# First loads in another order, transposes one slot earlier, and four blocks of z and g moved

**Trace summary.** One profiled execution on the slowest core, in us unless ns is written; L12 is line 12 of the kernel. 1 busy time (PEld: TensorE's weight loads), 2 busy tenths in 40 slices (PEclk: granted clock), 3 DMA queues, 4 the chain that ended last, 5 costly groups with the idle time before them and its releaser, 6 DMA issues.

```text
span 1485.3 us, 25359 instructions; the slowest of 8 cores (1466.0 to 1485.3 us)
## 1 busy us (share of the span) xinstructions
PE 1366.9 (92%) x7789; PEld 722.8 (49%) x7789; DVE 866.2 (58%) x1606; ACT 544.8 (37%) x1270; POOL 388.7 (26%) x519
## 2 busy tenths in 40 slices
PE   1899999999789999998989988989999999999994
PEld 0344444344346566665445433444444555665663
DVE  0343454547458767776855665766577554454655
ACT  2401011568343233335656562243423432103024
POOL 0300000201224344443611333445344220000002
PEclk9999999999889999999999998999999999999997
DMA  7845534466768856564466854756574343544613
GB/s 170 210 75 78 87 57 70 73 157 152 165 138 194 216 127 125 119 129 88 90 146 167 181 99 83 143 122 130 104 154 84 61 71 55 110 78 82 119 40 128
DMA packets 107938, 173.62 MB, mean 117 GB/s; under 512 B 26376, under 2 KB 63264, under 8 KB 107808
## 3 DMA queue, kind: packets, MB, share of 16 engines
q0 software_dynamic: 26784, 86.16, 37.1%
q1 hardware_dynamic: 81024, 85.84, 18.8%
HBM read 219.95 MB, written 38.16 MB: 174 GB/s over the span
## 4 chain that ended last, share of the span: by engine, by line
PE 74%; DVE 8%; DMA 6%; issue 5%; ACT 5%; POOL 1%; SPq 1%; DVEq 0%; ACTq 0%; POOLq 0%
PE pd L882 71%; PE pr L882 2%; DVE b_xn L1393 2%; DMA b_x<-xT 2%; DMA zg_t<-b_buf 1%; DVE b_buf L1393 1%; ACT b_buf L1135 1%; DMA b_mixed<-st_ssd 1%; ACT L1135 1%; DVE b_x L1393 1%; DMA xc_t<-b_buf 1%; DVE b_xdt L1390 1%; DVE b_xdtw L1390 1%; DMA qkb_t<-b_buf 1%; ACT b_rstd L1135 1%
## 5 line engine op out<-in xcount | busy, mean ns | idle before, releaser
L882 PE MATMUL pd<-b_xn,b_ring 128*128 128x384 bf16 (+2 forms) x4040 | 786.8, 354 | 48.8 <-DVE b_xn L1393 18.7
L882 PEld LDWEIGHTS pd<-b_xn,b_ring 128*128 128x128 bf16 (+1 forms) x4040 | 396.5, 99 | 414.3 <-issue 87.7
L1135 ACT ACTIVATE b_buf<-pd 128x384 f32<-128x384 f32 (+1 forms) x274 | 147.3, 540 | 532.0 <-PE pd L882 491.1
L882 PE MATMUL pd<-b_gT,b_ring 128*128 128x384 bf16 (+2 forms) x1800 | 336.1, 344 | 5.7 <-DVE b_x L1393 4.5
L1393 DVE SCALAR_TENSOR_TENSOR b_buf<-b_buf,pd 128x384 f32<-128x384 f32 (+1 forms) x220 | 133.4, 607 | 301.0 <-ACT b_buf L1135 300.8
L1660 POOL DMA_DIRECT2D b_ring<-wst x186 | 104.4, 562 | 655.5 <-PE pd L882 612.1
L882 PEld LDWEIGHTS pd<-b_gT,b_ring 128*128 128x128 bf16 x1800 | 173.2, 98 | 153.1 <-issue 9.5
L1393 DVE SCALAR_TENSOR_TENSOR b_x<-pd,b_x 128x384 f32<-128x384 f32 (+2 forms) x328 | 191.0, 596 | 76.4 <-PE pd L882 75.6
L1390 DVE TENSOR_TENSOR b_gT<-b_buf,pd 128x384 bf16<-128x384 f32 (+1 forms) x220 | 133.7, 608 | 54.0 <-PE pd L882 40.8
L1393 DVE SCALAR_TENSOR_TENSOR b_xn<-b_x,b_pv,b_rstd 128x384 bf16<-128x384 f32 (+1 forms) x85 | 74.8, 911 | 35.4 <-ACT b_rstd L1135 35.3
L882 PE MATMUL pd<-b_ring,b_xn 128*128 128x512 bf16 x408 | 95.0, 381 | 0.5 <-DVE b_x L1393 0.5
(11 more groups left out here) (146 smaller groups left out, 1077.0 us busy)
## 6 DMA issues: line engine op xcount, KB each, us to landing
b_ring<-wst POOLq DMA_DIRECT2D x120, 512.0 KB, 7.1
b_ring<-wst POOLq DMA_DIRECT2D x32, 384.0 KB, 5.2
b_ring<-wst POOLq DMA_DIRECT2D x32, 320.0 KB, 4.8
zg_t<-b_buf SPq DMA_DIRECT2D x34, 256.0 KB, 4.0
b_bca<-acum_t SPq DMA_DIRECT2D x17, 512.0 KB, 7.5
b_qkb<-qkb_t SPq DMA_DIRECT2D x17, 384.0 KB, 6.4
b_x<-xT SPq DMA_DIRECT2D x3, 1536.0 KB, 15.5
b_xc<-xc_t SPq DMA_DIRECT2D x17, 256.0 KB, 4.2
```

The lines of the kernel that those rows point to most:

```text
L882: return e.matmul(out, lhsT=lhsT, rhs=rhs, start=start, stop=stop)
L1135: return e.activation(out=out, in_=in_, func=func, **kw)
```

**Old kernel.**

- median of 3 runs: 1490.25 us (1488.53 to 1491.7)
- the profiled execution's own time: 1486.8 us
- its span on the slowest core (all: 1466.0 to 1485.3): 1485.3 us
- TensorE matmul (PE) busy: 1366.9 us, 92%
- VectorE (DVE): 866.2 us, 58%
- ScalarE (ACT): 544.8 us, 37%
- GpSimd (POOL): 388.7 us, 26%
- PE busy, 0 to 60 us: 24.6 us
- PE busy, 375 to 450 us: 59.9 us, granted clock 0.93, 0.80, 0.86 in its three thirds
- PE busy, 900 to 1150 us: 231.2 us

**Task.**

```python
def _swiglu(x, w_up, w_down):
    gate, up = jnp.split(x @ w_up, 2, axis=-1)
    return (jax.nn.silu(gate) * up) @ w_down

def _mixer(h, ...):
    z, xbc, dt, q, k, v, g, gk_lr = _split(h @ w_in, SSD_SPLITS + GLA_SPLITS)
    # SSD: causal conv of width 4 on xbc, silu, a scan with carried state, then rms(y * silu(z))
    # GLA: a scan over q, k, v with a decay from gk_lr, then rms(o) * silu(g)
    ...
    return mixed @ w_out, new_states

x = x + 0.5 * _swiglu(_rms(x, g_ffn1), w_ffn1_in, w_ffn1_out)
x = x + mixer(_rms(x, g_mix))
x = x + 0.5 * _swiglu(_rms(x, g_ffn2), w_ffn2_in, w_ffn2_out)
y = _rms(x, g_final)
```

**Patch.** It has three parts. At the start, the GpSimd queue puts only four weight loads ahead of its other work (six before), the fifth and sixth come behind the first norm's N2; the second weight load waits for the sixth block of the first x tile instead of the last; the second x tile is issued when the first has landed instead of when the second weight has; and a small parameter load is the first one on the queue. At the end of half 0's projections, eight blocks of z and g used to stand around the norm of half 1's first tile; now only those of chunks 4 and 5 do, and those of chunks 6 and 7 (z6, z7, g6, g7) are spread between the first four FA units of half 1, in the order FA0 z6 FA1 z7 FA2 g6 FA3 g7, with N2 units of the next tile between. The first loads of the recurrence and the first three sample states follow them, a load of the recurrence waits for the stores of its own chunk's z, g or v and not for those of the half, and the sample slots begin three slots later. In half 1's recurrence a chunk's transposes into `mixed` (`mix`) stand in slot 9 and not in slot 10.

```diff
@@ -263,6 +263,11 @@
     return tile_by_tile(lambda ti: [("WO", h, dc, ti) for dc in range(8)], last, range(NTILE[h]))
 
 
+
+LATER = [("TM", 0, w, c) for w in "zg" for c in (6, 7)]
+FIRST_LOADS = [("LD" + w, 0) for w in ("a", "qkb", "xc", "v", "z", "g")] + [("LS", q) for q in range(3)]
+
+
 def proj_units(h, norms, nxt):
 
 
@@ -283,8 +288,8 @@
 
     xb = [(cc, ti) for cc in range(8) for ti in range(nt)]
     zg = [("TM", h, w, c) for w in "zg" for c in CHUNKS[h]]
-    late = [u for u in zg if nxt and u[3] >= 4]
-    other = [("QK", h, b, ti) for b in (2, 3) for ti in range(nt)] + [u for u in zg if u not in late]
+    late = [u for u in zg if nxt and 4 <= u[3] < 6]
+    other = [("QK", h, b, ti) for b in (2, 3) for ti in range(nt)] + [u for u in zg if u not in late and u not in LATER]
     done = 0
     n = len(xb)
     for k in range(n + 3):
@@ -314,8 +319,7 @@
             late = late[1:]
     if not nxt:
         return out
-    loads = [("LD" + w, 0) for w in ("a", "qkb", "xc", "v", "z", "g")] + [("LS", q) for q in range(3)]
-    return out + nxt[2:10] + late[:2] + nxt[11:] + late[2:] + loads
+    return out + nxt[2:6] + late[:1] + nxt[6:10] + nxt[11:] + late[1:]
 
 
 def sample_slots():
@@ -338,12 +342,12 @@
         return [("LD" + w, nxt)] if nxt is not None else []
     return [[("R", p), ("gq1", p)], [("seg", p), ("gq2", p)], [("xs", p), ("gt", p), ("scm", p)] + ld("qkb") + ld("a"), [("xd", p)],
             [("y", p)], [("att", p), ("tz", p)] + ld("xc"), [("om", p), ("ssq", p), ("o4a", p)] + ld("z"),
-            [("mty", p), ("o4b", p)] + ld("v"), [("mtg", p)] + ld("g")] + ([[]] if p in CHUNKS[1] else []) + [[("mix", p)]]
+            [("mty", p), ("o4b", p)] + ld("v"), [("mtg", p)] + ld("g")] + [[("mix", p)]]
 
 
 def rec_slots(h, offset):
 
-    slots = [[], [], [], []] + sample_slots() if h == 0 else [[]]
+    slots = [[]] * 7 + sample_slots() if h == 0 else [[]]
     ps = [p for p in CHUNKS[h] if p > 0]
     start = len(slots)
     for i, p in enumerate(ps):
@@ -398,6 +402,8 @@
     o.insert(o.index(("N1", 1, 0, 0)) + 1, ("AX",))
     o += proj_units(0, lambda ti: norm(1, 0, nA - 1) if ti == 0 else [], norm(0, 1, 0) + norm(0, 1, 1)[:2])
     u = ffn_units(0, 1, lambda ti: norm(0, 1, 1)[2:] if ti == 0 else norm(0, 1, 2) if ti == 1 else [], lambda ti: norm(1, 1, ti))
+    k = max(j for j, x in enumerate(u) if x[0] in ("FA", "FU") and x[5] == 0 and x[4] < HEAD[1]) + 1
+    u = weave(u[:k], LATER) + FIRST_LOADS + u[k:]
     pu = proj_units(1, lambda ti: norm(1, 1, nB - 1) if ti == 0 else [], [])
     k = pu.index(("XH", 1, 0, 0))
     o += merge(u + pu[:k], rec_slots(0, 9)) + pu[k:]
@@ -438,7 +444,8 @@
     freed = {}
     for s in range(NR, len(prev)):
         freed.setdefault(last_use[prev[s]], []).append(s)
-    out = [("WL", s) for s in range(NR)]
+    out = [("WL", s) for s in range(4)]
+    freed[("N2", 0, 0, 0, 7)] = list(range(4, NR))
     pending, since = [], 0
     where = {u: k for k, u in enumerate(order)}
     for k, u in enumerate(order):
@@ -488,7 +495,9 @@
             if kind == "ob":
                 self.stores[b] += 1
                 if u[0] in ("QK", "GA", "XF", "TM", "AT"):
-                    self.kinds[(u[1], "a" if u[0] == "AT" else "qkb" if u[0] in ("QK", "GA") else "xc" if u[0] == "XF" else u[2])] = list(self.stores)
+                    kind = "a" if u[0] == "AT" else "qkb" if u[0] in ("QK", "GA") else "xc" if u[0] == "XF" else u[2]
+                    for ch in [u[3]] if u[0] == "TM" else CHUNKS[u[1]]:
+                        self.kinds[(ch, kind)] = list(self.stores)
                 until = ("ob%s" % b, 16 * self.stores[b])
             last[b] = until
 
@@ -1654,7 +1663,7 @@
                     if s >= NR:
                         at.wait_ge("pe", P.slot_rel[P.prev[s]])
                     elif s == 1:
-                        at.wait_ge("xk7", 16)
+                        at.wait_ge("xk5", 16)
                     elif s == 4:
                         at.wait_ge("x1", 16)
                     e.dma_start(out=slotv(s)[:, 0:cols], in_=wst_d[src, :, 0:cols]).then_inc(sem["w%d" % P.place[s]], 16)
@@ -1819,7 +1828,7 @@
 
                 def stored(p, w):
 
-                    for b, n in enumerate(P.kinds[(0 if p < CHUNKS[1][0] else 1, w)]):
+                    for b, n in enumerate(P.kinds[(p, w)]):
                         at.wait_ge("ob%d" % b, 16 * n)
 
                 def AT(i, h, c):
@@ -1911,10 +1920,9 @@
                             e.dma_start(out=oconv_p_d.rearrange("p (k s) -> p k s", k=8), in_=hist).then_inc(sem["outs"], 16)
 
                 xv = xT_d.rearrange("(k p) t -> p k t", p=128)
+                e.dma_start(out=pv[:, 0:PV_CW], in_=pvec_d[:, 0:PV_CW]).then_inc(sem["pvg"], 16)
                 for kc in range(8):
                     e.dma_start(out=xT[:, kc, 0:512], in_=xv[:, kc, 0:512]).then_inc(sem["xk%d" % kc], 16)
-                    if kc == 3:
-                        e.dma_start(out=pv[:, 0:PV_CW], in_=pvec_d[:, 0:PV_CW]).then_inc(sem["pvg"], 16)
                 for (h, ti), n in xsem.items():
                     if (h, ti) == (1, 0):
                         at.wait_ge("w5", 16)
@@ -1923,7 +1931,7 @@
                         e.dma_start(out=wgk2[0:16, :], in_=wgk2_d).then_inc(sem["wgk"], 16)
                         e.dma_start(out=ch, in_=sconv_d.rearrange("p (k s) -> p k s", k=8)).then_inc(sem["conv"], 16)
                     if (h, ti) == (0, 1):
-                        at.wait_ge("w1", 16)
+                        at.wait_ge("xk7", 16)
                     if (h, ti) != (0, 0):
                         c = xtile(h, ti)[2]
                         e.dma_start(out=xT[:, :, c], in_=xv[:, :, c]).then_inc(sem[n], 16)
```

**Outcome.** The kernel needs nearly the same time, 0.34% less.

The change takes 1485.64 us (median of 14 runs) where the kernel before takes 1488.58 us (14 runs beside it). The ratio is 0.9966, with a 95% interval of 0.9951 to 0.9981: 5 us faster, by 2.8 to 7.3.

A forecast was written before the change was run, and what follows sets the result against it. TensorE's order of work was taken to bound the kernel. From 1490.25 us, 8 gained at the start, 2 lost net between the halves and 0 for the transposes gave 1484 us, range 1476 to 1493.

The forecast's parts named there:

- I count 0, give or take 3 us: Half 1's transposes one slot earlier: may remove some of TensorE's 7.4 us on the copy of mixed, or wait for gated output.
- 8 us gained: Kernel start: FA0 and FA1 fill idle time from near 25 us and the second tile's norm comes earlier, all on the path.
- the 42.2 us of the prediction: Kernel start before the change: the time at which the prediction has the first FA units begin.
- the 1 to 2 us reckoned: Kernel start: second x tile, issued at about 16 us, not 22.8, lands only this much earlier, sharing DMA engines with three weights.
- the norm is then done near 43 us: Kernel start: second tile's norm, after its x tile and about 7 us of ScalarE's squares and copies; sum of squares previously ended at 51.0 us.
- a stall of 7 to 8 us right there: Between the halves, at FA2: z0 and z1 hold their weight buffers until z7; a load takes 6.2 us plus its issue.
- net 2 us lost: Between the halves: about 5 us gained from free silu buffers for FA2 and FA3, against a 7 to 8 us weight stall.
- as forecast (5): Between the halves: FA2's and FA3's waits of 3.1 and 2.0 us for silu buffers go, about 5 us gained.

**Why the prediction was right, and where its parts were not.**

The total was right: 1484 us forecast, 0.4% under the kernel before, and 1485.64 us measured, ratio 0.9966. That was luck in good part, for the sum behind it was wrong in all three terms, and their errors cancelled. The measured parts are 11 us gained by the earlier transposes, 2 us gained at the start, and 7 us lost by the moved blocks of z and g. The forecast had 0, 8 and 2. The main cause of the gain is the transposes' new slot, and with the moved blocks left out the other two parts alone reach 1476.14 us, ratio 0.9920.

- **The transposes: "I count 0, give or take 3 us". This step failed, and it is the main cause of the measured gain.** With the transposes into `mixed` one slot earlier and nothing else changed, the kernel takes 1476.73 us, ratio 0.9925 (0.9911 to 0.9938). I had the right row in hand, TensorE waiting 7.4 us in eight pieces for the copy of `mixed`, and the right counter-cost, a wait for the gated output, but set them equal without looking. The latter is 6.4 us in five pieces, so those two do nearly cancel. What paid is the rest: waits of 3.5 us for `b_t` and 3.2 us for `b_attT` went, and one for `b_xdtw` fell from 3.0 to 1.0 us. These belong to other steps of the recurrence. The list of slots is one shorter now, so each step stands beside other FFN matmuls than before; that this shift removed them is the likely reading and was not tried by itself. All waits of TensorE between the first and the last output-projection matmul, where half 1's recurrence runs, fell from 26.1 to 17.5 us, and the stretch itself, in the median of the cores, from 352.5 to 345.5 us.

- **The start: "8 us gained". The mechanism was right, the size was not.** FA0 and FA1 did begin at 25.5 us and not near 40 (TensorE's timeline before has their first matmul at 39.8 us; the 42.2 us of the prediction is where the chain of waits enters them), since GpSimd no longer stood at its fifth weight load with three N2 behind it. But those 14 us fill idle time: the path runs over the second x tile. That landed 1.6 us earlier (36.9 to 35.3 us, medians of the cores; 34.0 on the slowest, 37.1 on another), inside the 1 to 2 us reckoned. The step that failed is "the norm is then done near 43 us". It was done at 46.6 us on the slowest core and at 48.0 in the median, against 50.6 before. From the tile's landing it takes 6.1 us of squares and copies; then 2.9 us until a PSUM bank is free, because FA0's silu stands behind these squares in ScalarE's order; then 3.6 us for the norm's eight sums. The prediction had 7 us, nothing, and 1 us for these. So the steady start moved by 2.7 us in the median (61.9 to 59.2; core by core from 0.2 us later to 5.0 earlier, as the tile landed), and with the first loads alone changed the ratio is 0.9985 (0.9973 to 0.9997). ScalarE idles for 14.5 us on the x tile with FA0's results waiting in PSUM; a silu put into that idle time was not tried, and I estimate from the 2.9 us and the slow sums that it could give back some 3 to 5 us. The Trainium skill, Perfetto Trace Analysis, in its section on the tensor engine's instructions, says that ScalarE, VectorE and GpSimd take their instructions strictly first in, first out; the trace agrees, with its 14.5 us of ScalarE idling while FA0's results wait.

- **The clock took part of it.** The same eight sums take 3.57 us in every core after 8.6 to 11.7 us of idling, and 1.89 us in the kernel before, where matmuls went before them. On the slowest core the granted clock of the ten microseconds from 40 us is 0.59, most of it at half speed (1.2 GHz) and the rest at full (2.4 GHz). The Trainium skill, TensorE: Matmul & The Clock Gate, in its section on how the clock oscillates in real kernels, says that gaps in the matmul stream bring the clock down; the trace agrees. The sums began 9.1 us after the tile's landing where it was 11.9 before, and of these 2.8 us the slower clock took back 1.7.

- **The moved blocks: "a stall of 7 to 8 us right there" was right, "net 2 us lost" was not.** The buffers of the two weights z0 and z1 are held until z7, FA2 is the next unit, and all eight cores stood there for 7.3 to 9.7 us, median 8.3. The waits on silu buffers held by z and g stores, 5.7 us in the median, went, as forecast (5). Those two alone make a loss of 2.6 us. What was missing is a third term: the recurrence's first loads now stand behind g7's store, GpSimd waits for them with an N2 of the third tile behind, and TensorE waits 4.6 to 6.2 us for that N2, median 5.8, which was not there before; its other waits for N2 in the stretch fell from 5.4 to 2.0 us, so this makes 2.4 us more. That makes 5.0 us of waits. The granted clock is lower there too, 0.85 to 0.89 from 370 to 450 us against 0.87 to 0.96 before, at a price that no run separates. Together the blocks, with the loads and sample slots moved beside them, cost 7 us (3 to 11, estimated from the two intervals): without them, but with the other two parts, the kernel takes 1476.14 us.

- **That the held buffers are the cause of the weight stall was tested directly.** With z6 and z7 ahead of FA0 and all else as in the change, no core waits for a weight, and the kernel takes 1471.73 us, ratio 0.9883 (0.9860 to 0.9906), 12 us under the change, of which the weight stall is 8.3. The g blocks, the loads and the sample slots are still where the change put them, so these show no cost: with none of them moved the ratio is 0.9920 (0.9897 to 0.9942). It was the place of the two z blocks, which kept the buffers that the third unit needs, that cost more than the whole part lost.

What stays open: the N2 wait behind GpSimd's queue was not tried alone. The transposes' own place and the slot list shorter by one were not parted. And some 3 us of the 11 are a smaller spread between the cores: the median core's span fell by 8.4 us, as the waits did, and the slowest core's by 11.3.

**What to carry to other kernels.**

When a unit is moved, ask of each buffer it reads how long it is now held and who is next to need it: here one order put the last reader of a weight buffer directly ahead of the unit for which that buffer had to be refilled, and a load of 7 to 10 us was laid bare. When TensorE is given earlier work, ask first what the stretch ends on (here the second x tile, 1.6 us earlier, and not the first matmuls, 14 us earlier); then follow the new results to the engine that empties PSUM and look at what stands ahead of them in that engine's list. And a slot moved in a software pipeline (steps of several chunks interleaved with other matmuls) has to be priced by all waits of the stretch, not by the one wait it is next to: eight pieces of 0.9 us were traded for five of 1.3 us, and the gain came from the others.

**What the runs showed of the hardware that was not expected.**

- The first loads in the new order fill an idle stretch, yet with these loads alone changed the mean granted clock of the first 62 us fell from 0.99 or 1.00 to 0.87 to 0.89 on all cores. TensorE now goes idle a second time in the midst of it, and behind that matmuls of 512 columns take 0.45 us and not 0.24 (3.57 and 1.89 us for eight).
- With the first loads alone changed, the stretch of half 1's recurrence took 356.8 us in the median and not 352.5, at the same sum of waits (26.4 and 26.1 us) and with the same program there. The cores of both executions fall into line by their granted clock from 900 to 1170 us: at 1.00 the stretch took 349.8 to 352.7 us (seven cores), at 0.99 353.2 (one), at 0.98 355.1 to 357.6 (eight). So two cores with nearly equal waits differed by up to 8 us of 350. What brings a core to one or the other is not shown.
- Two weight loads issued together after z7 took 9 us to the first one's use, where the load that held the start of the kernel before took 6.2 us. The median of all loads of that size (512 KB) is 7.1 us before and 6.7 in the change: the price of a load that comes at the last moment is its own, not the median's.
